# Normalised input kept as fp32r halves, three products in every projection, branches reordered, delta-rule tiles streamed to the scan

## The diff under test

- `adaln` and `norm1` become one stage, `front`. The weights of the modulation come in eight 1 MB pieces by k, between the token tiles; the four row groups of its products go to four different groups of 32 output partitions. Scale and shift are applied in a pass of their own over whole rows of `hT`, which also makes a high part (fp32r) and a low part (fp32r, in the place of the plain one). DVE and GpSimd share the low parts.
- `three` replaces every f32 matmul on `hT`: high x high, high x low, low x high, in fp32r. The weights' parts are made in each stage: ACT copies the high part, GpSimd (in the attention DVE too) subtracts. The weights of the recurrence and the delta rule come in host-ordered column blocks of 128 (`w_cols`).
- `lru` runs first, one chunk of 128 channels at a time, its projections, gate matmuls and the late modulation rows (now in pieces of 256 columns, four groups of output partitions each) put between each other; its result goes to DRAM and comes back in the finish of the delta rule.
- The delta rule's gates and z move into its projection stage; q leaves out the context tokens. k, v, q tiles go to DRAM, and the scan loads them tile by tile, with the loads issued by ACT. The scan also makes the gate weights' parts (24 times an ACT copy and a GpSimd subtraction of 128 x 1024).
- The finish multiplies with the stored silu(z) after transposing; the merge holds three weight buffers and splits weights by branch.

```diff
--- before.py
+++ after.py
+    def keep_hidden(self):
+
+        self.hT_at = self.nc.sbuf_base
+        self.x_high = self.keep("hT_x_high", [P, KD, SEQ], F32R)
+        self.x_plain, self.x_low = self.keep_split("hT_x", [P, KD, SEQ])
+        self.ctx_at = self.nc.sbuf_base
+        self.ctx_high = self.keep("hT_ctx_high", [P, KD, CTX], F32R)
+        self.ctx_plain, self.ctx_low = self.keep_split("hT_ctx", [P, KD, CTX])
+
+    def h(self, k, t0, n):
+
+        parts, o = ((self.ctx_high, self.ctx_low), 0) if t0 < CTX else ((self.x_high, self.x_low), CTX)
+        return tuple(a[:, k, t0 - o:t0 - o + n] for a in parts)
...
+def three(nc, out, a, b, first, last):
+
+    nc.tensor.matmul(out, a[0], b[0], start=first, stop=False)
+    nc.tensor.matmul(out, a[0], b[1], start=False, stop=False)
+    return nc.tensor.matmul(out, a[1], b[0], start=False, stop=last)
 
...
-def adaln(core):
-
+def front(core):
...
+            def modulation(k):
+                if k == 0:
+                    pe.wait_ge(s_silu, 1)
+                pe.wait_ge(s_w[k], 16)
+                for r in range(ROWS):
+                    mm = nc.tensor.matmul(ps[32 * r:32 * r + 2, r, :], core.silu_c[:, k, :], w[:, k, r, :],
+                                          start=(k == 0), stop=(k == KD - 1))
+                if k == KD - 1:
+                    mm.then_inc(s_am, 1)
+
+            pe.wait_ge(s_con, 16)
+            turn(0)
+            turn(1)
+            for k in range(KD):
+                modulation(k)
+                if k + 2 < NT - 1:
+                    turn(k + 2)
+            pe.wait_ge(s_ra, 2)
+            pe.wait_ge(s_rd, 2)
+            for r in range(ROWS):
+                for n in range(4):
+                    tr = nc.tensor.transpose(ps[:, r, 2 * n:2 * n + 2], rows[32 * r:32 * r + 2, n * P:(n + 1) * P],
+                                             ident[32 * r:32 * r + 2, 32 * r:32 * r + 2])
+            tr.then_inc(s_col, 1)
+            turn(NT - 1)
...
+            dve.wait_ge(s_sc, 1)
+            dve.wait_ge(s_ed, NT)
+            dve.wait_ge(s_ea, NT)
+
+            def low(k):
+                dve.wait_ge(s_hi, 2 * k + 2)
+                for plain_k, high, low_k, _ in spans(k):
+                    op = v.tensor_tensor(low_k, plain_k, high.bitcast(F32), ALU.subtract)
+                op.then_inc(s_ld, 1)
+
+            for k in range(KD + 2):
+                if k < KD:
+                    for plain_k, high, low_k, s in spans(k):
+                        v.tensor_scalar(plain_k, plain_k, core.scale1[:, k, s:s + 1], shift1[:, k, s:s + 1],
+                                        ALU.mult, ALU.add).then_inc(s_mod, 1)
+                if k >= 2 and k - 2 not in LOW_POOL:
+                    low(k - 2)
+            dve.wait_ge(s_ld, KD - len(LOW_POOL))
...
 def lru(core):
...
+        JOBS = [("x", 0), ("x", 1), ("g", 0), ("g", 1), ("x", 2), ("g", 2), ("g", 3), ("x", 3), ("y", 0), ("g", 4), ("g", 5),
+                ("y", 1), ("g", 6), ("g", 7), ("y", 2), ("y", 3)]
+        LATE = dict(x=2, g=2, y=4)
+        NLATE = 4 * KD
...
+            def project(kind, c):
+                j = chunk(kind, c)
...
-            for n, (c, d) in enumerate(UNITS):
+                    for t0, n, at in PIECES if kind == "x" else PIECES[1:]:
+                        o = bank_of(kind, c) + at
+                        mm = three(nc, flat[:, o:o + n], (wh[:, j % 2, k, :], wl[j % 2][:, k, :]), core.h(k, t0, n),
+                                   k == 0, k == KD - 1)
+                mm.then_inc(s_mx if kind == "x" else s_my, 1)
+
...
+            def late(m):
+                q, k = divmod(m, KD)
+                pe.wait_ge(s_lw[m % 2], 16 * (m // 2) + 16)
+                for r in range(4):
+                    mm = nc.tensor.matmul(ps[32 * r:32 * r + 1, 6 + q // 2, 256 * (q % 2):256 * (q % 2) + 256],
+                                          core.silu_c[:, k, 0:1], late_w[:, m % 2, r, :],
+                                          start=(k == 0 and q % 2 == 0), stop=(k == KD - 1), skip_group_check=True)
+                mm.then_inc(s_lm, 1)
+
+            for i, (kind, c) in enumerate(JOBS):
+                if kind == "g":
+                    gates(c)
+                else:
+                    project(kind, c)
+                for m in late_after(i):
+                    late(m)
...
+            def low(j):
+                pool.wait_ge(s_wh, j + 1)
+                g.tensor_tensor(wl[j % 2][:], w[j % 2][:], wh[:, j % 2].bitcast(F32), ALU.subtract).then_inc(s_wl, 1)
+
...
 def swa_project(core, qT, kT, V):
...
-                        mm = nc.tensor.matmul(out[:, a:b], hT[:, k, n * P:(n + 1) * P], w[:, k, a:b],
-                                              start=(k == 0), stop=(k == KD - 1))
+                for k in range(KD):
+                    if n == 0:
+                        pe.wait_ge(s_wlp if k % 2 else s_wld, k // 2 + 1)
+                    for a, b in ((0, KV0), (KV0, 768)) if n >= CT else ((KV0, 768),):
+                        mm = three(nc, out[:, a:b], core.h(k, n * P, P), (wh[:, k, a:b], wl[:, k, a:b]), k == 0, k == KD - 1)
                 mm.then_inc(s_mm, 1)
...
+            for k in range(0, KD, 2):
+                dve.wait_ge(s_wh, k + 1)
+                v.tensor_tensor(wl[:, k, :], w[:, k, :], wh[:, k, :].bitcast(F32), ALU.subtract).then_inc(s_wld, 1)
...
 def gdn_project(core, G):
...
+            def load(j):
+                if j >= RAW:
+                    sp.wait_ge(s_mm, j - RAW + 1)
+                sp.dma_start(w[j % RAW][:].rearrange("p k n -> p (k n)"), io["w_cols"][2 * C5 + j]).then_inc(s_w[j % RAW], 16)
+
+            def store_tokens(c):
+                if c < C5:
+                    return
+                sp.wait_ge(s_tk, c + 1)
+                sp.dma_start(dram[:, :, c // C5, c % C5, :], tok[:, c % 2]).then_inc(s_ok[c % 2], 16)
+
+            def store_turned(c):
+                sp.wait_ge(s_tbk, turns(c + 1))
+                t0 = first_tile(c)
+                sp.dma_start(dram[:, t0:, 3 if c < C5 else 0, c % C5, :],
+                             back[:, c % 2, t0 * P:].rearrange("p (t c) -> p t c", c=P)).then_inc(s_ot[c % 2], 16)
+            load_w_in(core, sp, w_ab[:], AB0, 16, s_wab)
+            for j in range(RAW):
+                load(j)
+            for c in range(CH + 2):
+                if c + RAW < CH + NZ:
...
+            for j in range(CH + NZ):
+                pool.wait_ge(s_wh, j + 1)
+                g.tensor_tensor(wl[j % RAW][:], w[j % RAW][:], wh[:, j % 2].bitcast(F32), ALU.subtract).then_inc(s_wl, 1)
...
+            def project(j, base, pieces):
+                pe.wait_ge(s_wl, j + 1)
+                for k in range(KD):
+                    for t0, n, at in pieces:
+                        mm = three(nc, flat[:, base + at:base + at + n], (wh[:, j % 2, k, :], wl[j % RAW][:, k, :]), core.h(k, t0, n),
+                                   k == 0, k == KD - 1)
+                mm.then_inc(s_mm, 1)
+
+            pe.wait_ge(s_wab, 16)
+            for t0, n, at in PIECES:
+                for kk in range(2):
+                    for part in range(2):
+                        for q in range(4):
+                            k = 2 * q + kk
+                            mm = nc.tensor.matmul(by_channel[32 * q:32 * q + 16, at:at + n], w_ab[:, k, :],
+                                                  core.h(k, t0, n)[part].bitcast(F32), start=(kk == part == 0), stop=(kk == part == 1))
+            mm.then_inc(s_abc, 1)
             for c in range(CH):
-                pe.wait_ge(s_w[(c // 2) % 2], 16 * (c // 4 + 1))
...
                     pe.wait_ge(s_raw, c)
-                for t0, n, at in PIECES:
-                    for k in range(KD):
-                        mm = nc.tensor.matmul(flat[:, at:at + n], w[:, (c // 2) % 2, k, (c % 2) * P:(c % 2 + 1) * P],
-                                              hT[:, k, t0:t0 + n], start=(k == 0), stop=(k == KD - 1))
-                mm.then_inc(s_mm, 1)
+                project(c, 0, PIECES[1:] if c < C5 else PIECES)
+                if c == 0:
+                    pe.wait_ge(s_abka, 2)
+                    pe.wait_ge(s_abkd, 2)
...
+                    for t in range(NT):
+                        mm = nc.tensor.matmul(ab[:, t, :], abc[:, t * P:(t + 1) * P], core.k("sel"), start=True, stop=True)
+                    mm.then_inc(s_ab, 1)
                 if c:
                     by_tokens(c - 1)
+                if c == 1:
+                    pe.wait_ge(s_g, 1)
+                    for d in range(2):
+                        nc.tensor.matmul(sums[:, :, 4 * d:4 * d + 4], core.k("tri128")[:, d * P:(d + 1) * P],
+                                         G.g[:, :, 4 * d:4 * d + 4], start=True, stop=True)
+                    nc.tensor.matmul(total, core.k("blk"), G.g[:], start=True, stop=True).then_inc(s_sum, 1)
                 if 2 <= c <= 2 * C5 + 1:
                     turn_back(c - 2)
-            by_tokens(CH - 1)
```

(140 more changed lines are left out.)

978 lines of the change are left out of this document (531 added, 447 removed).

## The computation

```python
hx = modulate(rmsnorm(x, norm1_g[layer]), mx[0], mx[1])
hc = modulate(rmsnorm(cx, norm1_g[layer]), mc[0], mc[1])
...
px = jnp.split(hx @ w_in, IN_SPLITS, axis=-1)
pc = jnp.split(hc @ w_in, IN_SPLITS, axis=-1)
a_x, a_c = gdn_mixer(px[0:6], pc[0:6], gdn_conv_w, gdn_a_log, gdn_dt_bias, gdn_onorm_g, need_ctx)
b_x, b_c = swa_mixer(*px[6:9], *pc[6:9], swa_qnorm_g, swa_knorm_g, swa_sink, need_ctx)
c_x, c_c = lru_mixer(px[9], px[10], pc[9], pc[10], lru_conv_w, lru_conv_b, ...)
out_x = merge((a_x, b_x, c_x), px[11], w_branch, w_out)
...
x = x + mx[2] * ox
hx = modulate(rmsnorm(x, norm2_g[layer]), mx[3], mx[4])
x = x + mx[5] * expert_choice_ffn(hx, w_router[layer], w_exp_gate[layer], w_exp_up[layer], w_exp_down[layer])
```

## The kernel as it stood

| stage | from, us | length, us | PE busy, us |
|---|---|---|---|
| modulation | 0 | 53 | 34 |
| norm, transpose | 53 | 46 | 18 |
| delta rule, projection | 99 | 252 | 233 |
| delta rule, gates | 351 | 38 | 22 |
| delta rule, scan | 389 | 664 | 645 |
| delta rule, finish | 1053 | 73 | 62 |
| recurrence: x projection | 1126 | 78 | 70 |
| recurrence: the rest | 1204 | 212 | 156 |
| attention | 1416 | 270 | 228 |
| merge | 1686 | 159 | 135 |
| output projection, router | 1845 | 163 | 137 |
| experts | 2008 | 1209 | 1104 |

### Profiler output for the unedited kernel

How to read it: one execution, slowest core, us unless ns; L and a number is a source line. 1 busy time by engine, 2 the same in 40 slices (tenths; PEclk the granted TensorE clock), 3 DMA queues, 4 the chain that set the end, 5 groups by cost and what they waited for, 6 DMA issues and landing times. The chain is left out here.

```text
span 3217.5 us, 39785 instructions
## 1 busy us (share of the span) xinstructions
PE 2843.9 (88%) x16108; PEld 1947.3 (61%) x16108; DVE 1818.9 (57%) x1816; ACT 1339.4 (42%) x1316; POOL 1250.8 (39%) x501
## 2 busy tenths in 40 slices
PE   5799699999999898759888888199999999999998
PEld 2455255555555343225566766088788888778886
DVE  1344222332223214635554454779999999999997
ACT  2243122122211203321553333176666766666675
POOL 0000011112111101102773310397777777777776
PEclk8899799999999899979899988599999999999999
DMA  4100011110110012220006412499999999999995
GB/s 165 57 26 14 14 39 32 41 51 31 41 41 34 30 68 86 95 81 1 1 10 221 137 72 85 163 367 373 373 376 374 367 375 375 374 373 374 373 371 208
DMA packets 79116, 538.03 MB, mean 167 GB/s; under 512 B 8453, under 2 KB 14725, under 8 KB 54154
## 3 DMA queue, kind: packets, MB, share of 16 engines
q1 hardware_dynamic: 74378, 519.40, 42.6%
q0 software_dynamic: 4608, 16.78, 2.1%
HBM read 506.79 MB, written 29.36 MB: 167 GB/s over the span
## 5 line engine op out<-in xcount | busy, mean ns | idle before, releaser
L2197 DVE TENSOR_TENSOR moe_w_low<-moe_w,moe_w_high_sb 128x3072 fp32r<-128x3072 f32 x189 | 910.5, 4830 | 94.1 <-ACT moe_w_high_sb L2150 94.0
L2042 POOL TENSOR_TENSOR moe_w_low<-moe_w,moe_w_high_sb 128x1024 fp32r<-128x1024 f32 (+1 forms) x192 | 768.2, 4060 | 403.4 <-ACT moe_w_high_sb L2150 402.1
L2150 ACT CAST moe_w_high_sb<-moe_w 128x4096 fp32r<-128x4096 f32 x192 | 699.2, 3642 | 157.9 <-PE ps L2071 145.1
L2071 PE MATMUL ps<-moe_w_high_sb,moe_xT_high 128*128 128x512 f32 x1024 | 405.1, 396 | 24.0 <-POOL moe_w_low L2042 19.8
L2071 PE MATMUL ps<-moe_w_low,moe_xT_high 128*128 128x512 f32 x1024 | 400.1, 391 | 0.0
L2071 PE MATMUL ps<-moe_w_high_sb,moe_xT_low 128*128 128x512 f32 x1024 | 399.9, 391 | 0.0
L2071 PEld LDWEIGHTS ps<-moe_w_high_sb,moe_xT_high 128*128 128x128 f32 x1024 | 192.9, 188 | 73.1 <-POOL moe_w_low L2042 31.2
L957 PE MATMUL ps<-hT,gdn_w_in 128*128 128x512 f32 (+1 forms) x576 | 211.3, 527 | 10.1 <-DMA gdn_w_in<-w_in 7.9
L2071 PEld LDWEIGHTS ps<-moe_w_high_sb,moe_xT_low 128*128 128x128 f32 x1024 | 192.8, 188 | 41.0
L2071 PEld LDWEIGHTS ps<-moe_w_low,moe_xT_high 128*128 128x128 f32 x1024 | 193.1, 189 | 38.8
L1529 POOL TENSOR_TENSOR gdns_bm<-gdns_bm,gdns_D 128x256 f32<-128x256 f32 x20 | 14.5, 727 | 495.4 <-ACT gdns_D L1455 495.4
(11 more groups left out here) (328 smaller groups left out, 4602.8 us busy)
## 6 DMA issues: line engine op xcount, KB each, us to landing
moe_w<-w_experts SPq DMA_DIRECT2D x192, 2048.0 KB, 9.7
lru_w_in<-w_ada SPq DMA_DIRECT2D x16, 1024.0 KB, 5.0
gate_logits<-gain_and_affinities SPq DMA_DIRECT2D x48, 256.0 KB, 2.0
mix_w_branch<-w_mix SPq DMA_DIRECT2D x16, 768.0 KB, 4.5
mix_sigmoids<-gate_logits SPq DMA_DIRECT2D x16, 768.0 KB, 4.2
w_ada_sb<-w_ada SPq DMA_DIRECT2D x4, 2048.0 KB, 17.2
gdn_w_in<-w_in SPq DMA_DIRECT2D x6, 1024.0 KB, 5.5
gate_w_sb<-w_gates SPq DMA_DIRECT2D x12, 512.0 KB, 3.6
```

What stands on the lines that cost most here:

```text
L2042: g.tensor_tensor(wl[j % RING][:, a:], w[j % RING][:, a:], wh[:, j % SPLIT, a:].bitcast(F32), ALU.subtract).then_inc(s_lop, 1)
L2071: mm = nc.tensor.matmul(out, lhs(a, k), rhs(b, k), start=(first and n == 0 and m == 0), stop=(last and n == len(ks) - 1 and m == 2))
L2150: nc.scalar.copy(wh[:, j % SPLIT, :], w[j % RING][:]).then_inc(s_hi, 1)
L2197: v.tensor_tensor(wl[j % RING][:, 0:DVE_COLS], w[j % RING][:, 0:DVE_COLS], wh[:, j % SPLIT, 0:DVE_COLS].bitcast(F32), ALU.subtract).then_i ...
```

## Measured

The kernel now needs 7.6% less time.

The changed kernel takes 2971.12 us (median, 2969.8 to 2972.25) against 3214.26 us before: 0.9242 of the time, 95% interval 0.9228 to 0.9256. The profiled execution of it has a span of 2970.5 us, 247 us less than before.

What follows compares the result with a forecast made beforehand. TensorE was taken to bound the stages touched; scan 50, delta rule's other stages 65, recurrence 85, attention 25, front 25 and merge 10 us less sum to 260, so 3214.6 us becomes about 2955, range 2880 to 3050.

Steps and rivals of the forecast that it cites:

- Price of the products: Three fp32r products in place of one 512-column f32 matmul of 868 ns: 660 to 725 ns, about a fifth less.
- Scan: Delta rule's scan: gate logits, 333 us, shrink by some 70 us; counted as 50 for gaps, weight splits and tile loads.
- Recurrence: Recurrence stage, 290 us: 85 us less.
- three named causes: Recurrence: projections a fifth cheaper, late rows in four output groups side by side, no serial hand-over per chunk; together 85 us.
- the third cause: Recurrence: no serial hand-over per chunk, part of the 85 us less, without a size of its own.
- Attention: Attention stage: 25 us less, from products and from weights that arrive in pieces.
- The other part of the step: Attention: weights that arrive in pieces, part of the 25 us less, without a size of its own.
- Delta rule outside the scan: Projection, gates and finish, 363 us: 65 us less by cheaper products, q without context, gates folded in, z moved, against stores.
- Moving z: Delta rule: z no longer in a stage by itself, its work moved in; part of the 65 us less.
- Front and merge: Front: 25 us less by overlapping modulation and norm, against some 18 us for the parts' pass; merge: 10 us less.
- The feared other side: Copies, loads and GpSimd passes lengthen the scan's chain: scan +120 us, projections without gain, about 3240 us; chance of slower 0.04.

## Afterwards

### Why the prediction was right, and which of its terms were wrong

**The outcome.** The forecast was 2955 us (2880 to 3050) by a sum of 260 us less; measured were 2971.12 us, 243 us less than 3214.26 (0.9242, 0.9228 to 0.9256), and 247 us less by the spans of the two profiles. The main cause is in two parts. With every three-product group turned back into one f32 matmul, and all else as changed, the kernel took 3083.11 us: the cheaper products carry 112 us. The other 135 us of the spans (131 by the medians) are the rearrangement as a whole: work side by side in TensorE's output groups, stages folded into others, and one piece of a branch prepared while another is multiplied. Of its pieces only the output groups of the late rows were tried by themselves (20 us).

**Price of the products: within the forecast.** The forecast put three fp32r products at 660 to 725 ns against 868 ns for one f32 matmul of 512 columns. The starts of fp32r instructions stand 233 ns apart, 699 ns for three, and those of the two f32 instructions of a matmul 429 ns, 858 ns. So a matmul saves 159 ns, at the low side of "about a fifth". The Trainium skill, page "FP8 and Floating Point Precision", section "TensorE Precision Notes", says that true FP32 takes 4 passes through the array; the traces are near it, with 858 / 233 = 3.7 times one fp32r product.

**Scan: the term was mis-sized, 50 us forecast, 25 measured.** The forecast let the gate logits in the scan shrink by 70 us of work and took off 20, for what hides in gaps and for the new work of splitting the gate weights into high and low parts. The work shrank by 60 us: with f32 put back TensorE's busy time in the scan is 60 us longer. Of these 60 the stage gave back 49, and of 84 more, with one further product taken away, 60; the share that comes back is 0.82 and then 0.72. What failed is that the new work was inside the same 20 us: the rearrangement by itself makes the scan 24 us longer (664 us before, 688 with all of the rearrangement and f32 products). With the splits of 22 of the 24 weight groups left out, and their loads, the scan shrank by 12.7 us: TensorE had stood idle twice for 4.3 us until GpSimd had the next low part, and had worked at the lower clock for about as long behind each pause. With GpSimd's first rows put ahead of its first two splits, the scan shrank by 7.1 us. Some 4 of the 24 us are left. Even then the first matmul came only 5.9 us after the stage's start, after a wait for a tile from DRAM, and before the change it came after 1.4 us; that this is the rest was not tested.

**Recurrence: mis-sized, 85 us forecast, 71 measured.** Two of the three named causes were found at work: output groups and products. The four rows of late modulation in four output groups, turn by turn, give 20 us (with all in one group the stage grew from 219.3 to 239.1 us). The Trainium skill, page "TensorEngine Tiling (Array Packing)", section "Tiling Modes", lists 128x32 as four tiles; the traces agree, with 1.04 us against 3.61 for the same sixteen instructions, 3.5 times. The cheaper products give only 9 us here, though three for one save 159 ns x 144 = 23 us of work: TensorE was busy 167 of 219 us, and pauses swallow the rest. The pauses cost clock too: the stage's granted clock was 0.87, and 0.92 with the late rows in one group, where TensorE paused for 39 us instead of 53. The other 41 us are what is left for the third cause, the new order of the chunks without a hand-over for each; that was not tested by itself.

**Attention: mis-sized, 25 us forecast, 14 measured.** 13 are the products (the stage took 269.2 us with f32); they may be up to 16, as the same stage took between 253.1 and 255.9 us in five kernels that have it unchanged. The other part of the step, weights that arrive in pieces let the stage begin sooner, failed. TensorE does begin after 5 us instead of 10, but then gets one k-piece at a time from DVE and GpSimd. The start of the attention in the changed kernel, then in the kernel before (granted clock is the third figure from the end):

```profile
295.00:300.00 5.00, 2.99 (x10) 2.30 (x11) 3.34 (x2) 4.26 (x6) 4.39 (x3) 0.50 1.06 423
300.00:305.00 5.00, 3.68 (x13) 2.89 (x14) 3.06 (x2) 1.10 (x2) 5.00 (x5) 0.50 0.40 169
305.00:310.00 5.00, 5.00 (x24) 5.00 (x25) 1.50 (x7) 1.92 (x4) 0.30 (x3) 0.50 0.00 0
310.00:315.00 5.00, 5.00 (x30) 4.47 (x29) 1.50 (x7) 0.79 (x4) 0.00 (x0) 0.91 0.00 0
```

```profile
1426.00:1430.00 4.00, 4.00 (x10) 3.19 (x11) 0.00 (x0) 0.00 (x0) 0.64 (x4) 0.50 0.56 235
1430.00:1435.00 5.00, 5.00 (x23) 4.37 (x22) 1.50 (x7) 0.64 (x3) 0.00 (x0) 0.92 0.00 0
```

Before, TensorE started at 1426.0 without pauses and was at 0.92 in the next stretch. After, it was busy 3.0 and 3.7 of 5 us, with a pause for each piece, and the clock stayed at the lower level (0.50, 1.2 GHz) for 15 us. The two context tiles were done 20.9 us after the stage's start, against 19.1 before: the earlier start was given back.

**Delta rule outside the scan: undersized, 65 us forecast, 89 measured.** 40 are the products. With f32 products the stages are still 48 us shorter. No run takes these apart, but two things account for them by the traces. q without the context tokens leaves out as much as 16 matmuls of 512 columns, 14 us at 858 ns. And the gates, a stage of 38 us, nearly vanish: their product with the input takes 11 us in four output groups (548.5 to 559.5 us) where it took 20, though it is now done for the high and for the low part, and their chain of small DVE steps runs beside the projection. Before, then the first and the last instructions after:

```profile
353.67 19.96 PE L1060 MATMUL ps<-hT,gdn_w_ab 128*16 128x256 f32 x48 [4.66 <-DMA gdn_w_ab<-w_in]
```

```profile
548.48 1.05 PE L1203 MATMUL ps<-hT_ctx_high,gdn_w_ab 128*16 128x256 f32 x8 [3.86 <-DMA gdn_w_ab<-w_in]
...
558.57 1.03 PE L1203 MATMUL ps<-hT_x_low,gdn_w_ab 128*16 128x512 f32 x8
```

Moving z should change little, as far as the sums tell: its 64 matmuls are 55 us of f32 work in either place, and the finish shrank by 54 us, from 73 to 19.

**Front and merge:** 25 and 10 us forecast, 28 and 17 measured. The forecast took off 18 us for the pass that applies scale and shift and makes the two parts of the input, a figure that no row of the kernel before gave; the pass took 25 us (44.8 to 69.5 us of the changed kernel). So the rest of the front shrank by 53 us where the forecast counted on 43. What in the merge gave the 17 us (three weight buffers, splits by branch, later loads) was not tried.

**Why the sum held.** Scan, recurrence and attention gave 50 us less than forecast, the delta rule's other stages, merge, front and the rest 37 us more. The sum was right by errors that cancel, which is luck, and not by right terms. The feared other side, splits and loads in the scan's chain for 120 us, was the right direction at a fifth of the size.

### What to carry to other kernels

Price a cheaper product by the distance of its starts, on both sides of the comparison, but pay it out by the stage: here 0.82 of the work came back in a scan in which TensorE was busy 92% of the time, and 0.41 (9 of 23 us) in a recurrence where it was busy 76%. Small products with few output rows belong in different groups of 32 output partitions, which gave 20 us in the recurrence, and chains of small steps beside a projection rather than in a stage of their own. Work that a trick brings with it (splits, loads) has to be a term of its own in the sum. Such work can have room on its engines and still hold TensorE up, when it is queued behind a step that waits. And the first thing that each engine does after a barrier has to be what the critical engine waits for.

### What the runs showed of the hardware

A VectorE instruction on 8 columns took 2.35 us instead of 0.17 while GpSimd subtracted a 128x1024 tile (recurrence of the changed kernel, in order of time):

```profile
75.02 0.17 DVE L343 TENSOR_TENSOR lru_par<-lru_par 128x8 f32<-128x8 f32 x1
...
75.22 2.35 DVE L344 TENSOR_SCALAR lru_par<-lru_par 128x8 f32<-128x8 f32 x1
77.60 2.29 DVE L343 TENSOR_TENSOR lru_par<-lru_par 128x8 f32<-128x8 f32 x1
79.93 0.17 DVE L344 TENSOR_SCALAR lru_par<-lru_par 128x8 f32<-128x8 f32 x1
```

GpSimd's two subtractions ran from 75.19 for 4.68 us, and each of the two long instructions ends about when one of them does: VectorE is held until GpSimd's instruction ends, not slowed in proportion. The same stands in the front: three times a VectorE instruction on 128x1024 took 2.82 us instead of 0.81, each begun 0.1 us after a GpSimd subtraction of 2.38 us and ended 0.5 us after it. The Trainium skill, page "GPSIMD Engine Reference", section "Specifications", says that the two share the SBUF interfaces and contend where VectorE's instruction is in a 2-port mode or has two SBUF inputs; of the two long instructions on 8 columns the second has two such inputs and agrees, the first may be in such a mode, which no trace here tells. So GpSimd's low parts are not free for a chain that runs on VectorE, even where their own time hides.
